# State-space stage of a hybrid decoder layer: zero fills, copies and lag matrices moved between engines, and the order of the units changed

**Profile.** How to read it: one execution, slowest core, us unless ns; L and a number is a source line. 1 busy time by engine, 2 the same in 40 slices (tenths; PEclk the granted TensorE clock), 3 DMA queues, 4 the chain that set the end, 5 groups by cost and what they waited for, 6 DMA issues and landing times.

```text
span 1322.1 us, 20480 instructions
## 1 busy us (share of the span) xinstructions
PE 1234.6 (93%) x7789; PEld 1002.9 (76%) x7789; DVE 829.2 (63%) x1366; ACT 307.2 (23%) x724; POOL 338.3 (26%) x404
## 2 busy tenths in 40 slices
PE   6989898999999669999999999998999999999997
PEld 5788776668887445565778888887888888888886
DVE  6996432137888477787765645778564465467455
ACT  5485111120010355665411011123000000000002
POOL 5943234312220012332211211100111112513440
PEclk9999999889999889999999999999999999999999
DMA  9324455556667333535463312430131131131101
GB/s 257 105 65 139 153 135 154 152 198 250 236 235 256 99 93 105 161 100 158 166 235 100 112 48 98 174 128 16 65 127 64 64 128 64 64 125 67 64 0 65
DMA packets 122001, 166.15 MB, mean 126 GB/s; under 512 B 36448, under 2 KB 90400, under 8 KB 117552
## 3 DMA queue, kind: packets, MB, share of 16 engines
q1 hardware_dynamic: 103408, 104.72, 25.5%
q0 software_dynamic: 8080, 50.58, 10.7%
q10 hardware_dynamic: 10416, 9.54, 2.2%
HBM read 159.34 MB, written 13.84 MB: 131 GB/s over the span
## 4 chain that ended last, share of the span: by engine, by line
PE 86%; DVE 8%; issue 3%; ACT 3%; DMA 0%; POOL 0%; another core or an unknown queue 0%; ACTq 0%; DVEq 0%; PEldq 0%
PE PS L2562 45%; PE PS L2122 14%; PE PS L2299 9%; PE PS L2100 4%; PE PS L2254 2%; PE PS L2443 2%; PE PS L2411 2%; DVE small L1792 2%; PE PS L2473 1%; DVE PS L1790 1%; DVE R L1810 1%; PE PS L2278 1%; PE PS L2237 1%; PE PS L2448 1%; PE PS L2310 1%
## 5 line engine op out<-in xcount | busy, mean ns | idle before, releaser
L2122 PE MATMUL PS<-hT,stream 128*128 128x260 f32 (+1 forms) x800 | 185.5, 392 | 2.2 <-DVE hT L1395 0.7
L2562 PE MATMUL PS<-R,stream 128*128 128x260 f32 x752 | 175.8, 383 | 2.9 <-PE PS L2562 2.8
L2122 PEld LDWEIGHTS PS<-hT,stream 128*128 128x128 f32 (+1 forms) x800 | 151.6, 192 | 33.9 <-issue 5.8
L2562 PEld LDWEIGHTS PS<-R,stream 128*128 128x128 f32 x752 | 142.0, 190 | 28.0 <-issue 6.0
L2562 PE MATMUL PS<-R 128*128 128x260 f32 x592 | 135.6, 383 | 0.5 <-PE PS L2562 0.3
L2299 PE MATMUL PS<-R 128*128 128x256 f32 (+1 forms) x544 | 121.7, 383 | 5.2 <-DVE R L1633 2.4
L2562 PEld LDWEIGHTS PS<-R 128*128 128x128 f32 x592 | 112.1, 190 | 18.2 <-issue 1.2
L2299 PEld LDWEIGHTS PS<-R 128*128 128x128 f32 x544 | 102.0, 197 | 22.1 <-issue 6.1
L2562 PE MATMUL PS<-R,QO 128*128 128x260 f32 x496 | 113.8, 383 | 1.4 <-DVE QO L1842 1.4
L1930 DVE TENSOR_TENSOR R<-PS,R 128x260 f32<-128x260 f32 x100 | 42.6, 426 | 112.7 <-PE PS L2562 111.5
L2562 PEld LDWEIGHTS PS<-R,QO 128*128 128x128 f32 x496 | 93.8, 190 | 16.8 <-DVE QO L1842 2.2
(11 more groups left out here) (439 smaller groups left out, 1877.1 us busy)
## 6 DMA issues: line engine op xcount, KB each, us to landing
stream<-in_cache_kv_slc SPq DMA_DIRECT2D x128, 128.0 KB, 2.1
stream<-in_w_mlp_up SPq DMA_DIRECT2D x8, 2048.0 KB, 7.8
stream<-in_w_mlp_down SPq DMA_DIRECT2D x8, 2048.0 KB, 7.9
stream<-in_w_in SPq DMA_DIRECT2D x4, 2048.0 KB, 9.4
stream<-in_state_kv_win SPq DMA_DIRECT2D x16, 512.0 KB, 5.4
stream<-in_w_in SPq DMA_DIRECT2D x8, 1024.0 KB, 6.2
out_kv_win_sample<-in_state_kv_win POOLq DMA_DIRECT2D x1, 8176.0 KB, 43.4
R<-in_cache_kv_slc SPq DMA_DIRECT2D x56, 128.0 KB
```

What stands on the lines that cost most here:

```text
L2122: ins = M(pair(u)[0:w, hf, 0:HALF], lhs[k], rhs[k][:, HALF * hf:HALF * hf + HALF], start=(k == 0), stop=(k == n - 1))
L2562: ins = M(product_of(w, i)[:, c0:c1], lhs[:, k, :], rhs[:, k, c0:c1], start=(k == 0), stop=(k == nk - 1))
```

**Old kernel.**

| | before |
|---|---|
| time, median of 3 runs | 1322.46 us (1318.59 to 1323.94) |
| profiled execution: its time / its span | 1323.94 us / 1322.1 us |
| TensorE busy | 1234.6 us (93%) |
| VectorE busy | 829.2 us (63%) |
| ScalarE busy | 307.2 us (23%) |
| GpSimd busy | 338.3 us (26%) |
| shares of the chain that ended last | TensorE 86%, VectorE 8%, issue 3%, ScalarE 3% |

**Reference program.**

```python
def s5(u, h0, w):
    uc = u.astype(f32).reshape(b, t, S5_GROUPS, S5_CH)          # 32 groups of 16 channels
    a_bar = jnp.exp(lam * dt)                                   # 64 complex states per group
    b_bar = ((a_bar - 1.0) / lam)[..., None] * b_c
    bu = jnp.einsum('gnc,btgc->btgn', b_bar, uc.astype(jnp.complex64))
    a = jnp.broadcast_to(a_bar, bu.shape)
    a_cum, b_cum = lax.associative_scan(combine, (a, bu), axis=1)
    h = b_cum + a_cum * h0[:, None]                             # h_t = a_bar h_{t-1} + b_bar u_t
    y = jnp.einsum('gcn,btgn->btgc', c_c, h).real + w['s5_d'].reshape(S5_GROUPS, S5_CH) * uc
    return y.reshape(b, t, S5_WIDTH), h[:, -1]
# layer: z = rmsnorm(x) @ w_in -> queries | keys, values | gates | u | merge gates
#        attention over compressed, selected and window rows; gelu(y) feeds a gated unit;
#        merge, output projection and MLP follow
```

**Change tried.** Zeros for `GP` and `TO5` come from two GpSimd fills instead of one ScalarE copy of a zero column. `kk` forms each lag matrix with the operands exchanged, 32 columns at a time, directly in the layout that `kt` produced, and `kt` is gone; the lag matrices lie in `QO`, in the place of a scan work tile, so the scan loop waits for `toeplitz` (and for GpSimd's `GP`) before its first round. The first chunk copies and the first halves of `TAB` are made by VectorE instead of ScalarE, and the lag addition and the page rows come ahead of them on VectorE. The unit `u3` stands ahead of the second pair of `ft`, and the `y` units stand later among the `q` units, the last one behind `q3`. `ssq_ready` and `zcol` are a declaration added and one removed; the scratch tile of the sample states is another one.

```diff
-    head += [("ft", 0, q) for q in range(2)] + [("kt",)] + [("ft", 1, q) for q in range(2)] + u_tiles[3:]
+    head += [("ft", 0, q) for q in range(2)] + u_tiles[3:] + [("ft", 1, q) for q in range(2)]
-    rest = [q_units[6], ("h0",), q_units[7], q_units[4], ("y", 0), q_units[5], ("y", 1), q_units[0], ("y", 2),
-            q_units[1], ("y", 3), q_units[2], q_units[3], ("st",)]
+    rest = [q_units[6], ("h0",), q_units[7], q_units[4], q_units[5], ("y", 0), q_units[0], ("y", 1), q_units[1],
+            ("y", 2), q_units[2], q_units[3], ("y", 3), ("st",)]
-ENDS_BEHIND = [("h0",), ("q", 7), ("y", 0), ("y", 1)]
-COPIES_BEHIND = {("u", 3): 0, ("q", 6): 1, ("q", 7): 2, ("q", 4): 3}
+ENDS_BEHIND = [("h0",), ("q", 4), ("y", 0), ("y", 1)]
+COPIES_BEHIND = {("ft", 1, 1): (1,), ("h0",): (2, 3)}
...
-        KTS = QO[:, 6464:6976]
-        KPS = KVU[:, 1552:2064].rearrange("p (i c) -> p i c", i=NST)
+        KPS = QO[:, 6464:6976].rearrange("p (i c) -> p i c", i=NST)
-        W5 = [R[:, 14848:14848 + T]] + [QO[:, c:c + T] for c in (6464, 6976, 3 * NT)]
+        W5 = [R[:, 14848:14848 + T]] + [QO[:, c:c + T] for c in (6464, 6976, 7488)]
...
             elif k == 1:
                 eng.wait_ge(gp_ready, 1)
                 eng.wait_ge(pair_full, U_H0 + 1)
-                eng.wait_ge(toe_ready, 1)
... GpSimd
+            nc.gpsimd.memset(GP, 0.0)
+            nc.gpsimd.memset(TO5, 0.0)
             nc.gpsimd.memset(UC[:, :, 0:NB], 0.0)
...
-            pool.wait_ge(gp_zero, 1)
... ScalarE
-            nc.scalar.activation(R[:, 4096:10240], zcol.to_broadcast([P, 6144]), ACT.Copy).then_inc(gp_zero, 1)
...
                 elif kind == "kk":
-                    ins = nc.scalar.activation(KTS, pr[:, 0, :], ACT.Copy)
-                elif kind == "kt":
                     ins = nc.scalar.activation(KPS, pr[:, 0, :].rearrange("p (i c) -> p i c", i=NST), ACT.Copy)
...
-                if u == U_FT:
-                    act.wait_ge(bas_ready, 1)
-                    nc.scalar.activation(TAB[:, 0, :, 0:64], BAS[:, 0], ACT.Copy)
-                    nc.scalar.activation(TAB[:, 1, :, 0:64], BAS[:, 1], ACT.Copy).then_inc(tab_ready, 1)
-                if label(unit) in COPIES_BEHIND:
-                    chunk_copies(COPIES_BEHIND[label(unit)])
+                for ii in COPIES_BEHIND.get(unit, ()):
+                    chunk_copies(ii)
                 if unit == ("h0",):
                     toeplitz()
... VectorE: the second half of the tables stood here
-            dve.wait_ge(tab_ready, 1)
-            dve.sem_inc(tables_done, 1)
-            dve.wait_ge(pair_free, U_KT + 1)
+            dve.wait_ge(pair_free, U_KK + 1)
             link(V.tensor_tensor(KPS[96:128], KPS[96:128], DI[96:128], ALU.add))
             dve.sem_inc(lag_ready, 1)
... the page rows
+            dve.wait_ge(zero_ready, 3)
+            dve.wait_ge(pair_free, AT["u", 3] + 1)
+            for tau in range(TAU):
+                V.tensor_copy(UC[32 * tau:32 * tau + 32, 0::4, NB:NB + NK], uT[0:32, :, tau:T:TAU])
+            V.tensor_copy(UC[0:32, 0::4, 0:NB], uT[0:32, :, T:NT])
+            V.tensor_copy(UC[96:128, 0::4, NB + NK:UCW], uT[0:32, :, T:NT]).then_inc(chunk0_ready, 1)
+            dve.wait_ge(pair_full, U_FT + 1)
+            V.tensor_copy(TAB[:, 0, :, 0:64], BAS[:, 0])
+            link(V.tensor_copy(TAB[:, 1, :, 0:64], BAS[:, 1]))
+            dve.wait_ge(power_ready, 8)
+            for half in range(2):
+                i8 = slice(8 * half, 8 * half + 8)
+                u_r, u_i = (x[:, i8].unsqueeze(2).to_broadcast([P, 8, 64]) for x in upw[7])
+                extend(TAB[:, 0, i8, 64:128], TAB[:, 1, i8, 64:128], TAB[:, 0, i8, 0:64], TAB[:, 1, i8, 0:64],
+                       u_r, u_i, (8, 64))
+            dve.wait_ge(dve_ch, n_ch[0])
+            dve.sem_inc(tables_done, 1)
...
             dve.wait_ge(rows_ready, 1)
             dve.wait_ge(pair_free, U_H0 + 1)
+            dve.wait_ge(toe_ready, 1)
+            dve.wait_ge(gp_ready, 1)
...
-                if ii == 1:
-                    dve.wait_ge(gp_ready, 1)
... TensorE
-                    for q in range(4):
+                    for i in range(NST):
                         for r in range(2):
-                            for i4 in range(4):
-                                i = 4 * q + i4
-                                ins = M(pr[32 * i4:32 * i4 + 32, 0, P * q:P * q + P], C0P[:, r, i, :], FP[:, r, i, :],
-                                        start=(r == 0), stop=(r == 1))
-                elif kind == "kt":
-                    pe.wait_ge(pair_free, U_KK + 1)
-                    for q in range(4):
-                        ins = tp(pr[:, 0, P * q:P * q + P], KTS[:, P * q:P * q + P])
+                            ins = M(pr[:, 0, 32 * i:32 * i + 32], FP[:, r, i, :], C0P[:, r, i, :],
+                                    start=(r == 0), stop=(r == 1))
...
-                pe.wait_ge(chunks_ready, ii + 1)
+                if ii == 0:
+                    pe.wait_ge(chunk0_ready, 1)
+                else:
+                    pe.wait_ge(chunks_ready, ii)
```

More of the change, by code:

```diff
@@ L185 @@
 U_KK = AT["kk",]
-U_KT = AT["kt",]
 U_H0 = AT["h0",]
 U_Y = [AT["y", ii] for ii in range(4)]
-ENDS_BEHIND = [("h0",), ("q", 7), ("y", 0), ("y", 1)]
-COPIES_BEHIND = {("u", 3): 0, ("q", 6): 1, ("q", 7): 2, ("q", 4): 3}
+ENDS_BEHIND = [("h0",), ("q", 4), ("y", 0), ("y", 1)]
+COPIES_BEHIND = {("ft", 1, 1): (1,), ("h0",): (2, 3)}
 NKU = 2 * NB
@@ L243, in build @@
         ssq, rstd = tiny(5), tiny(5)
-        epsb, zcol = tiny(1), tiny(1)
+        epsb = tiny(1)
         sqm = tiny(10).rearrange("p (t m) -> p t m", t=5)
@@ L287, in build @@
         yg_ready = sem("yg_ready")
+        ssq_ready = sem("ssq_ready")
         root_ready = sem("root_ready")
@@ L302, in build @@
         chunks_ready = sem("chunks_ready")
+        chunk0_ready = sem("chunk0_ready")
         ends_full = sem("ends_full")
@@ L306, in build @@
         gp_ready = sem("gp_ready")
-        gp_zero = sem("gp_zero")
-        tab_ready = sem("tab_ready")
-        bas_ready = sem("bas_ready")
         tables_done = sem("tables_done")
@@ L1036, in _ @@
                                   a[name].rearrange("(f g) c n -> (g c) f n", f=4)).then_inc(c_in, 16)
-            nc.scalar.activation(R[:, 4096:10240], zcol.to_broadcast([P, 6144]), ACT.Copy).then_inc(gp_zero, 1)
             def chunk_copies(ii):
-                act.wait_ge(pair_free, AT["u", 3] + 1)
+                act.wait_ge(pair_free, UNITS.index(("gemm", ("win", (C_U, 512)), 3, P, ("u", 3))) + 1)
                 act.wait_ge(zero_ready, 3)
@@ L1053, in toeplitz @@
                 act.wait_ge(lag_ready, 1)
-                act.wait_ge(gp_zero, 1)
+                act.wait_ge(zero_ready, 3)
                 for lag in range(TAU):
@@ L1385, in _ @@
             V = nc.vector
-            V.memset(zcol, 0.0)
             V.memset(epsb, EPS).then_inc(eps_ready, 1)
@@ L1519, in _ @@
                             ALU.mult, ALU.add).then_inc(rows_ready, 1)
+            dve.wait_ge(zero_ready, 3)
[15 more added lines that the diff above has]
+            dve.sem_inc(tables_done, 1)
             def sample_states():
-                w4 = [w[:, 0:P].rearrange("p (b i) -> p b i", b=NB) for w in W5[0:3] + [DEC]]
+                w4 = [w[:, 0:P].rearrange("p (b i) -> p b i", b=NB) for w in W5]
                 AR, AI, NI = (x.unsqueeze(1).to_broadcast([P, NB, NST]) for x in (abr, abi, nabi))
```

**Outcome.** New time over old: 1.0119, so slower.

The changed kernel took 1338.72 us (median of 4 runs, 1338.38 to 1339.96) against 1323.20 (4 runs, 1318.59 to 1324.13): ratio 1.0119, 95% interval 1.0095 to 1.0143, so 15.5 us slower. All 13 executions of the changed kernel on record lie between 1334.37 and 1342.39 us, with a median of 1338.23. The profiled execution took 1336.43 us with a span of 1334.6 us, 12.5 us more than the span before. TensorE's busy time rose from 1234.6 to 1245.3 us, VectorE's from 829.2 to 834.7, ScalarE's fell from 307.2 to 294.2.

The account below looks back on a forecast made before the run. TensorE was taken to bound the state-space stage; tables 8.2 us later, plus 3.9 for the GELU wait, minus 1 of gaps, gave +11 us: 1333.5 us, range 1327 to 1339.

Parts of the forecast that it names:

- small gaps between state products: On TensorE in the state-space stage: some 1 us of gaps between state products goes, taken off the sum.
- VectorE's longer way to the rotation tables: On VectorE ahead of the first chunk ends: added work ends the tables about 8.2 us later, near 78; TensorE idles that much longer.
- the savings: On TensorE: the extra transpose unit and short eviction gaps vanish in the longer wait; some 1 us between state products goes.
- The wait behind the late state output: Behind the stage: the first key/value projection waits for the GELU eviction of the last state output, plus 3.9 us.
- The way to the other side: VectorE's copies and the GELU wait largely hidden, TensorE's 3.5 us idle near 141 us gone: about 1319 us; faster 0.05.
- The late scan loop: The scan loop starts later, near 83, waiting for the lag copies; state products stand a projection later, costing TensorE little.

**Why the prediction was right on the whole and where it missed.**

It said slower, 1333.5 us in a range of 1327 to 1339. Measured were 1338.72 us against 1323.20, 15.5 us slower, and 12.5 us by the profiled spans: slower as forecast, at the top end of the range. That the sum came near the 12.5 is in part luck, as two misses nearly cancel. The first chunk ends came 11.8 us later instead of 8.2, 0.9 of it standing at the third S5 input projection already, and a gap of 3.5 us went whose end the sum did not count. With the 4.1 us of the late state output that makes 12.4 (11.8 + 4.1 - 3.5). The 1 us of small gaps between state products that the sum took off stayed: 0.7 us before and after.

**Main cause: VectorE's longer way to the rotation tables.** The first chunk ends on TensorE, the products that form each chunk's end state, wait for these tables: with all or a part of the change they started 0.2 us behind the last table product wherever TensorE had a gap there. The change put the lag addition, the page rows, the first chunk copies and two table copies on VectorE ahead of the second table half. That alone, added to the kernel before, cost 11.3 us (ratio 1.0084, 1.0058 to 1.0110): the tables ended at 76.9 us of the span instead of just before 69.8, and TensorE stood 9.59 us before the first chunk ends instead of 3.82. With the old lag matrices and the earlier place of the last output both put back into the changed kernel, so that VectorE's work stayed, 10.2 us of the loss stayed too (ratio 1.0076, 1.0047 to 1.0105), and TensorE stood 11.6 us there. The prediction gave this term 8.2 us in the tables' end; alone it was about 7.2. The copies cost more than estimated (4.7 us for the chunk copies instead of 3), but the second table half became shorter, 9.2 us instead of 11.4, as most of it ran after GpSimd's products had ended, at 70.5 us.

**The step that failed: the new form of the lag matrices was given no cost.** The prediction named the transposing unit that goes among the savings, and no cost for the unit that stays. That unit still makes 32 fp32 products, which the records show as 64, but each now loads 128 columns of weights for 32 columns of output, where it loaded 32 columns for 128. In the changed kernel it took 10.47 us, before 1.95. These windows of the changed kernel show the unit (window: us; busy time of TensorE, its weight loads, VectorE, ScalarE, GpSimd with instructions; granted clock; DMA share, GB/s):

```profile
44.70:47.00 2.30, 2.30 (x23) 2.30 (x23) 2.16 (x13) 0.60 (x1) 2.12 (x4) 1.00 0.00 0
47.00:49.00 2.00, 2.00 (x16) 2.00 (x16) 1.93 (x5) 0.00 (x0) 2.00 (x4) 0.77 0.00 0
49.00:51.00 2.00, 2.00 (x12) 2.00 (x11) 2.00 (x3) 0.00 (x0) 1.80 (x4) 0.50 0.00 0
```

At the full clock a record takes 0.10 us (23 in 2.30), and the loads are busy throughout; at a granted clock of 0.50, the lower level of 1.2 GHz, it takes 0.17 (12 in 2.00). The unit pushed the fourth S5 input back, whose eviction came at 66.1 us instead of 60.6, and VectorE stood 4.63 us for it before its chunk copies. So the tables ended at 81.45 us and not near 78, though their second half got 2.8 us shorter (8.6 us), and TensorE's gap there was 6.17 us and not 12, as the lag matrices had filled the rest.

The Trainium skill ("TensorE: Matmul & The Clock Gate", LDWEIGHTS (loading the stationary operand)) says that a weight load takes time by its columns, whatever the contraction length. The trace agrees in direction: median loads of 110 ns for 32 columns before, and at least 190 ns for 128 columns after; four times the columns did not take four times as long.

**Yet this missed cost is not what made the kernel slower.** With the old lag matrices put back into the changed kernel, it took 1337.82 us, 0.9 less, which is no gain clear of the spread of the runs: TensorE waited 12.8 us for the tables instead of 6.2. Added alone to the kernel before, the new lag matrices cost 7.3 us (ratio 1.0050, 1.0033 to 1.0067), and 5.1 by the spans, of which 1.6 arose ahead of the unit. The two delays run side by side, and the later one counts.

**The wait behind the late state output: right.** The prediction said that the first key/value projection would wait 3.9 us for the GELU eviction, as it takes the same PSUM pair. It waited 4.13 us. With the last output moved ahead of the last query projection the changed kernel took 1332.74 us, 11.1 us above the kernel before in the same series instead of 15.5, and that wait was gone.

**The way to the other side came half true.** The prediction's strongest case for no loss had TensorE's 3.5 us of idle time near 141 us vanish. It did vanish, with the late output alone and in the changed kernel, where 0.3 us of idle time were left behind the last query projection. The late output added alone to the kernel before cost 2.8 us by the medians (ratio 1.0023, 1.0008 to 1.0039). In its trace the wait of 4.1 us and the vanished gap leave 0.5 us (75.2 us from the first chunk ends to the first key/value projection, 74.7 before); where the other 2 us arose is not shown. But in the changed kernel the VectorE and GELU waits were not hidden, so the time did not fall. What that gap waited for is open: it stood in all three kernels profiled with the old place of the output (3.5 to 3.6 us), and in none with another.

**The late scan loop: right that it is cheap.** The loop started at 92.7 us, not near 83, as the state transposes, behind which the last chunk copies and the lag copies stand, came 9.5 us later than before (75.07 us instead of 65.62). TensorE lost no more than 0.4 us by it; the state outputs now stand one projection later.

**What is left of the size.** The spans of the two profiled executions differ by 12.5 us; the medians by 15.5, with the kernel before varying from 1318.59 to 1324.13 us and the changed one from 1334.37 to 1342.39. The traces don't show where the 3 us between these two figures arose. One difference between the two profiles lies ahead of the S5 work that was changed: the first two projections took 14.29 us in the profiled execution before and 15.98 in that after. In the six other kernels that were profiled, three of them the kernel before with one part added, they took 15.9 to 17.2 us, with the granted clock below 1.00 in their first microseconds, as in the changed kernel. So this 1.7 us, of which 0.9 was left at the third S5 input projection, is not put down to the change.

**What to carry to other kernels.**

Work moved to an engine is priced on the wait that it lengthens: here VectorE's tables hold back TensorE's next products, so copies that cost TensorE no wait on ScalarE put the tables' end back: by 7.2 us, with the lag addition and the page rows. Price a matmul unit by its weight loads as well as its columns when its operands are exchanged, and ask of each added delay whether another one already covers it: undoing one of two parallel delays gave no gain clear of the spread (0.9 us), though it costs 7.3 us alone. When the order of units changes, see which unit takes the buffer of the one moved: an output whose eviction is long wants a long unit between it and the next user of its buffers.

**What the runs showed of the hardware.**

- TensorE's granted clock fell during the new lag matrices, while the records show TensorE busy without a gap: 1.00 at first, then 0.77 and 0.50 in the windows above, and 0.50 up to 58.3 us. It fell in all three profiled kernels with that form, and stayed at 1.00 through the old form in the five others (a unit of 1.95 us). The transposes behind it paid as well: 3.64 us for a group that took 1.94 at the full clock.
- A small VectorE copy can take as long as a GpSimd fill. In the changed kernel one 16-element copy took 3.58 us, over the same time as GpSimd's fill of 4096 elements; the same copy took 0.18 us in the kernel before. The Trainium skill ("SBUF — State Buffer", SBUF: two separate sides) says that VectorE and GpSimd share a port pair as an exclusive lock, held for a whole instruction; the length of the copy in these two lines agrees, while its record starts 0.04 us ahead of the fill's:

```profile
40.74 3.58 DVE L1479 COPY KVU<-QO 128x16 f32<-128x16 f32 x1
```

```profile
40.78 3.51 POOL L901 MEMSET R<- 128x4096 f32 x1
```

- VectorE's products of two SBUF operands on 512 elements took 1.1 to 1.2 us beside GpSimd's products and 0.69 without. In line with that the second table half ran from 8.6 us, with GpSimd done at 74.5, to 11.4 us in the changed kernel with the old lag matrices, with GpSimd at work until 78.
